# A fused two-layer backbone on one core: half-token mixer output, split scatter, first gate weights in spare units, a finer split of the elimination

## The diff under test

- The output projection, the residual, the second norm and the router's logits of layer 0 run by halves of 128 tokens, the second half of the tokens first. The gate, the gated y and their tiles move to other places in SBUF and PSUM.
- The scatter of an expert pair is issued in three parts: three tiles after the next pair's gather, three after its gate and up matmuls, two after the turning of its hidden activations.
- The first pair's gate weights, and no longer the second's, lie in the two spare units, and in layer 0 they are requested at the end of the last item. The unit that was loaded again once the first gate product was done is now filled before the pass begins, so the next request waits for the first up product.
- The selection matrix is built for the first pair's two experts and then for the others, and the turning of the gated selection moves from before the first gather to behind the first pair's gate and up matmuls.
- ScalarE copies the new state out of PSUM, and VectorE then updates the state from SBUF. TensorE no longer waits for it, nor for the bonus, at the top of an item.
- GpSimd takes 24, 31, 18, 18, 18, 24, 24 and 24 of the 31 substitution steps of the eight items instead of 24 of each.
- In a latent item the pairs of B and R are multiplied before the product with the inverse, and one of six block products of `n_pairs` is merged with another.

```diff
-SPLIT = 24
+SPLIT = (24, 31, 18, 18, 18, 24, 24, 24)
...
+                def first_gate():
                     if l == 1:
                         sp.wait_ge(v_ln, 8)
                         sp.wait_ge(sp_mm, VG)
-                    for e in range(2):
-                        fetch(0, e, 1, ahead_in, ahead[e])
-
+                        for e in range(2):
+                            fetch(0, e, 0, ahead_in, ahead[e])
+                        return
+                    sp.wait_ge(q3_ev, 2 * (NI - LAT0))
+                    for e, (done, n) in enumerate(((u_mm, 2 * NI), (y_mm, NI - LAT0))):
+                        sp.wait_ge(done, n)
+                        fetch(0, e, 0, ahead_in, ahead[e])
+
+                if l == 0:
+                    first_gate()
+                    sp.wait_ge(y_T, 2)
                 for j in ((1, 2, 0), (0, 1, 2))[l]:
                     if l == 0 and j == 0:
-                        second_gate()
-                        sp.wait_ge(o_mm, 8)
+                        sp.wait_ge(o_mm, 16)
                     for e in range(2):
                         n = U_EX[l] + 2 * j + e
                         if l == 1:
                             sp.wait_ge(*freed[n - RING])
-                        fetch(j, e, 0, loaded[n % RING])
+                        fetch(j, e, 1 if j == 0 else 0, loaded[n % RING])
                     if l == 1 and j == 0:
-                        second_gate()
+                        first_gate()
 
                 def stage(j, i):
 
 
-                    sp.wait_ge(used[j], 1 if j == 0 and i is THIRD else i)
+                    sp.wait_ge(used[j], i)
                     for e in range(2):
                         fetch(j, e, i, loaded[(U_EX[l] + 2 * j + e) % RING])
 
 
-                SECOND, THIRD = 1, 2
-                stage(0, THIRD)
-                for i in (SECOND, THIRD):
-                    stage(1, i)
-                    stage(2, i)
-                with sp.Fori(3, PAIRS) as i:
+                SECOND = 1
+                stage(1, SECOND)
+                stage(2, SECOND)
+                with sp.Fori(2, PAIRS) as i:
...
+                if n < LAST0:
+                    act.wait_ge(s_mm, n + 1)
+                    act.copy(W[:, 0:512], psum[:, 0:512]).then_inc(s_out, 1)
...
-                if lat(n) and n + 1 < NI:
-                    blocks_in(n + 1)
-                if n < LAST0:
-                    dve.wait_ge(s_mm, n + 1)
+                def state():
+                    dve.wait_ge(s_out, n + 1)
                     dve.wait_ge(dst, steps[0])
-                    more = psum[:, 1024:1536].rearrange("p (k c) -> p k c", c=HS)
+                    more = W[:, 0:512].rearrange("p (k c) -> p k c", c=HS)
                     f = bc(fac[n % 2], 2, [P, KT, HS])
                     if n < 2:
                         dve.tensor_tensor(S[d], more, f, ALU.mult).then_inc(s_ev, 1)
                     else:
                         link(dve.tensor_tensor(S[d], more, S[d], ALU.add))
                         dve.tensor_tensor(S[d], S[d], f, ALU.mult).then_inc(s_ev, 1)
+
                 if n + 2 < NI and lat(n + 2):
                     t = ITEMS[n + 2][1] - 2
                     dve.wait_ge(bon_mm, n + 2 - LAT0 + 1)
-                    dve.tensor_tensor(bonus[:, t, :], bonus[:, t, :], bank(3)[:, 0:16], ALU.add).then_inc(bon_ev, 1)
+                    dve.tensor_tensor(bonus[:, t, :], bonus[:, t, :], bank(1)[:, 0:16], ALU.add).then_inc(bon_ev, 1)
                     dve.wait_ge(bon_ev, n + 2 - LAT0 + 1)
+                if n + 1 < NI:
+                    blocks_in(n + 1)
+                if 1 < n + 2 < NI and not lat(n):
+                    blocks_out(n + 2)
+                if n < LAST0:
+                    state()
+                if n == NI - 1:
+                    gated(1)
...
+            def half_residual(t):
 
                 for m in range(KT):
-                    dve.wait_ge(s, q0 + (m // 2 * 2 + 2 if done else m // 2 + 1))
+                    dve.wait_ge(o_mm, m // 4 * 4 + 4 if t else 8 + m // 2 * 2 + 2)
+                    dve.scalar_tensor_tensor(out=xT[:, m, P * t:P * t + P], in0=mixed_at(t, m), scalar=modc[:, 0, 16 + m:17 + m, 0],
+                                             in1=xT[:, m, P * t:P * t + P], op0=ALU.mult, op1=ALU.add).then_inc(x_tile, 1)
+
+            def half_norm(t, scale):
+
+                cut = slice(P * t, P * t + P)
+                dve.wait_ge(n_rt, 4 - t)
+                link(dve.reciprocal(rs[:, cut], rs[:, cut]))
+                dve.wait_ge(x_tile, 8 * (2 - t))
+                for k in range(KT):
+                    dve.scalar_tensor_tensor(out=h2T[:, k, cut], in0=xT[:, k, cut], scalar=scale[:, k:k + 1], in1=rs[:, cut],
+                                             op0=ALU.mult, op1=ALU.mult).then_inc(n_m, 1)
+
+            for t in (1, 0):
+                half_residual(t)
+                half_norm(t, gs[:, 2, :])
...
+                for e in (slice(0, 2), slice(2, EXPERTS)):
+                    n = e.stop - e.start
+                    for t in range(NT):
+                        dve.tensor_tensor(e_s(pick, t, e), bc(rk[:, 16 * t + e.start:16 * t + e.stop], 2, [P, n, SLOTS]),
+                                          bc(iota[:, 0:SLOTS], 1, [P, n, SLOTS]), ALU.is_equal).then_inc(Q.picked, 1)
+                dve.wait_ge(Q.picked, 4)
...
-                if 1 <= n <= LAST0:
-                    pe.wait_ge(s_ev, n)
                 if lat(n - 1):
                     pe.wait_ge(q3_ev, 2 * nl)
-                if 1 <= n and n - 1 + 2 < NI and lat(n - 1 + 2):
-                    pe.wait_ge(bon_ev, n + 1 - LAT0 + 1)
...
+                    pe.wait_ge(m4_ev, n + 1)
+                    pairs(BTn, RTn, 2, 0, q3_mm)
+                    if n < LAST0:
+                        pe.wait_ge(bk_tok, 2 * n + 2)
+                    elif n + 1 < NI:
+                        pe.wait_ge(nr_ev, 2 * (n + 1) + 2)
+                    pairs(BTn, RTn, 4, 1, q3_mm)
...
             pe.wait_ge(wo_in, 32)
-            pe.wait_ge(yg_r, 4)
-            for m in range(8):
-                w = wo[m // 4].rearrange("p (k f) -> p k f", f=512)
-                product(bank(4 + m // 2)[:, T * (m % 2):T * (m % 2) + T], lambda k: w[:, k, P * (m % 4):P * (m % 4) + P],
-                        lambda k: ygT[:, k, :], KT).then_inc(o_mm, 1)
+            pe.wait_ge(yg_r, 1)
+            for m in range(7):
+                mixed(1, m)
+            turned_y(0, 4)
+            mixed(1, 7)
+            pe.wait_ge(yg_r, 2)
+            for m in range(4):
+                mixed(0, m)
+            half_norm(1)
+            pe.wait_ge(x_tile, 8)
+            for m in range(4, 8):
+                mixed(0, m)
+            half_logits(1)
+            pe.wait_ge(n_rt, 3)
+            half_norm(0)
+            half_tok(1)
+            half_logits(0).then_inc(lg_mm, 1)
+            half_tok(0)
...
+                if scattering:
+                    scattering(range(3, 6))
+                if q is FIRST:
+                    turn_gates(Q)
                 pe.wait_ge(Q.hidden, q + 1)
                 for k in range(FT):
                     mm = pe.transpose(bank(6)[:, P * k:P * k + P], he[:, P * k:P * k + P], ident)
                 mm.then_inc(Q.hidden_turned, 1)
+                if scattering:
+                    scattering(range(6, KT))
                 weights(2)
...
                 pe.wait_ge(ht_r, 4 * (l + 1))
-                turn_gates(Q)
-                gather(Q, 0, 4)
+                pe.wait_ge(Q.picked, 2)
+                gather(Q, 0, None)
                 expert_pair(l, Q, FIRST, weights(FIRST))
-                gather(Q, 1, 4)
-                scatter(Q, 0, 0, opening=True)
-                expert_pair(l, Q, SECOND, weights(SECOND))
+                gather(Q, 1, None)
+                pe.wait_ge(Q.given, 4)
+                first_out = lambda ms: scatter(Q, 0, 0, True, ms)
+                first_out(range(0, 3))
+                expert_pair(l, Q, SECOND, weights(SECOND), first_out)
                 with pe.Fori(2, PAIRS) as i:
-                    gather(Q, i, 4)
-                    scatter(Q, i - 1, i - 1)
-                    expert_pair(l, Q, i, weights(i))
+                    gather(Q, i, None)
+                    last_out = lambda ms: scatter(Q, i - 1, i - 1, False, ms)
+                    last_out(range(0, 3))
+                    expert_pair(l, Q, i, weights(i), last_out)
                 scatter(Q, PAIRS - 1, PAIRS - 1)
```

More of the change, by code:

```diff
@@ L811, in moe @@
                 Q = moe_s[l]
+                pair(Q, 0)
                 for b in range(4):
                     act.wait_ge(Q.turned, b + 1)
-                    act.copy(giveT[:, 2 * b:2 * b + 2, :], bank(4 + b).rearrange("p (a t) -> p a t", t=T)).then_inc(Q.given, 1)
-                with act.Fori(0, PAIRS) as i:
+                    act.copy(giveT[:, 2 * b:2 * b + 2, :], bank(b).rearrange("p (a t) -> p a t", t=T)).then_inc(Q.given, 1)
```

(127 more changed lines are left out.)

172 lines of the change are left out of this document (90 added, 82 removed).

## The computation

```python
    def step(s, inp):
        w_t, k_t, v_t, kk_t, a_t = inp[:5]
        sa = jnp.einsum('bhvk,bhk->bhv', s, kk_t)
        s = (s * w_t[:, :, None, :]
             - sa[..., None] * (kk_t * a_t)[:, :, None, :]
             + v_t[..., None] * k_t[:, :, None, :])
        y = None if r is None else jnp.einsum('bhvk,bhk->bhv', s, inp[5])
        return s, y
...
    y = ((y - mean) * lax.rsqrt(var + GN_EPS)).reshape(B, -1, D) * lnx_g + lnx_b + bonus.reshape(B, -1, D)
    out = (y.astype(h.dtype) * g) @ w_o
...
    for e in range(N_EXPERTS):
        he = jax.nn.silu(t @ w_gate[e]) * (t @ w_up[e])
        out = out + gates[:, e:e + 1] * (he @ w_down[e])
...
        x_lat = x_lat + gt1 * o_lat
        h_lat = ada_norm(x_lat, norm2_g[i], sh2, sc2)
```

## Where the time went without the edit

| what | value |
|---|---|
| median of three runs | 1495.91 us |
| profiled execution, its own time | 1500.45 us |
| its span | 1498.7 us |
| TensorE matmul busy | 1326.4 us, 89% |
| VectorE, ScalarE, GpSimd busy | 432.5, 370.7, 190.0 us |
| read from HBM | 317.94 MB |
| mean granted clock, share of full speed | 0.924 |

### One profiled run, no edit

How to read it: one execution, slowest core, us unless ns; L and a number is a source line. 1 busy time by engine, 2 the same in 40 slices (tenths; PEclk the granted TensorE clock), 3 DMA queues, 4 the chain that set the end, 5 groups by cost and what they waited for, 6 DMA issues and landing times.

```text
span 1498.7 us, 24077 instructions
## 1 busy us (share of the span) xinstructions
PE 1326.4 (89%) x10514; PEld 875.2 (58%) x10514; DVE 432.5 (29%) x868; ACT 370.7 (25%) x614; POOL 190.0 (13%) x425
## 2 busy tenths in 40 slices
PE   6699899987999798869999996789999969999996
PEld 4355446887988797764444543268447864445443
DVE  2501732377677436250000001020042050000003
ACT  4211143576555122131111110031120031111111
POOL 1000036266654330000000000000000000000000
PEclk9899799989699788869999999899999969999999
DMA  9973011000000300656899999795469718899992
GB/s 334 315 268 112 0 58 57 2 3 3 1 3 3 142 16 1 254 195 241 322 388 393 393 393 396 262 396 206 168 229 399 270 56 296 311 393 393 393 396 87
DMA packets 140875, 320.34 MB, mean 214 GB/s; under 512 B 6960, under 2 KB 8288, under 8 KB 140272
## 3 DMA queue, kind: packets, MB, share of 16 engines
q1 hardware_dynamic: 140288, 318.79, 57.7%
q0 software_dynamic: 64, 0.07, 0.1%
q10 hardware_dynamic: 432, 0.14, 0.0%
HBM read 317.94 MB, written 1.05 MB: 213 GB/s over the span
## 4 chain that ended last, share of the span: by engine, by line
PE 70%; DMA 9%; DVE 8%; POOL 3%; SPq 3%; ACT 3%; issue 3%; ACTq 0%; DVEq 0%; POOLq 0%
PE psum L1850 14%; PE psum L1376 12%; PE psum L1862 6%; PE psum L1480 4%; PE psum L1917 4%; PE psum L1954 4%; PE psum L1826 4%; PE psum L1834 3%; DMA arena<-in_ex_w_up 3%; DMA arena<-in_ex_w_down 3%; PE psum L1565 2%; PE psum L1391 2%; PE psum L1540 2%; POOL arena L334 2%; POOL arena L331 2%
## 5 line engine op out<-in xcount | busy, mean ns | idle before, releaser
L1850 PE MATMUL psum<-arena 128*64 128x512 f32 x1088 | 239.5, 597 | 18.6 <-DMA arena<-in_ex_w_down 15.5
L1376 PE MATMUL psum<-arena 128*128 128x512 f32 (+1 forms) x560 | 190.1, 501 | 1.4 <-DVE arena L1160 1.4
L1850 PEld LDWEIGHTS psum<-arena 128*64 128x64 f32 x1088 | 77.1, 138 | 171.2 <-issue 150.8
L1376 PEld LDWEIGHTS psum<-arena 128*128 128x128 f32 x560 | 108.9, 196 | 78.0 <-issue 69.8
L1862 PE MATMUL psum<-arena 128*64 128x512 f32 x544 | 122.2, 601 | 16.0 <-ACT arena L808 10.0
L1301 DVE TENSOR_TENSOR arena<-arena,psum 128x512 f32<-128x512 f32 x17 | 11.7, 687 | 356.9 <-PE psum L1850 356.9
L331 POOL TENSOR_TENSOR arena<-arena 128x31 f32<-128x31 f32 (+5 forms) x192 | 84.2, 439 | 83.9 <-DVE arena L1071 69.5
L1862 PEld LDWEIGHTS psum<-arena 128*64 128x64 f32 x544 | 45.5, 138 | 81.8 <-issue 81.8
L334 POOL TENSOR_TENSOR arena<-arena 128x31 f32<-128x31 f32 (+5 forms) x192 | 89.0, 464 | 15.0
L1826 PEld LDWEIGHTS psum<-arena 128*128 128x128 f32 x544 | 66.2, 202 | 14.2 <-issue 11.4
L1826 PE MATMUL psum<-arena 128*128 (+1 forms) x544 | 69.4, 289 | 1.8 <-ACT arena L814 1.4
(11 more groups left out here) (279 smaller groups left out, 1653.0 us busy)
## 6 DMA issues: line engine op xcount, KB each, us to landing
arena<-in_ex_w_up SPq DMA_DIRECT2D x34, 2048.0 KB, 18.0
arena<-in_ex_w_down SPq DMA_DIRECT2D x34, 2048.0 KB, 19.0
arena<-in_ex_w_gate SPq DMA_DIRECT2D x34, 2048.0 KB, 15.3
arena<-in_w_mod SPq DMA_DIRECT2D x24, 2048.0 KB, 11.9
arena<-in_sg_w_in SPq DMA_DIRECT2D x8, 2048.0 KB, 19.8
arena<-in_sg_w_out SPq DMA_DIRECT2D x4, 2048.0 KB, 21.2
arena<-in_rw_wk SPq DMA_DIRECT2D x2, 2048.0 KB, 20.7
arena<-in_rw_wv SPq DMA_DIRECT2D x2, 2048.0 KB, 8.5
```

The costliest lines, as they stand in the source:

```text
L1376: mm = pe.matmul(dest, lhs(i), rhs(i), start=(i == 0), stop=(i == k - 1))
L1850: mm = pe.matmul(bank(4 + j)[SLOTS * e:SLOTS * e + SLOTS, :], xs[:, k, SLOTS * e:SLOTS * e + SLOTS], w[2 * j + e][:, FFN * k:FFN * k + FFN ...
```

## Measured

New time over old: 0.9663, so faster.

The kernel after the change takes 1449.74 us, the median of four runs (1447.68 to 1451.40). The kernel before took 1498.20 us in the same comparison (1492.78 to 1511.55). The ratio is 0.9663, with a 95% interval from 0.9597 to 0.9729, so the kernel is 3.4% faster.

The account below looks back on a forecast made before the run. It took the substitution and TensorE's wait to bound the recurrence, a serial passage the handover, and weights the passes: 12 us recurrence + 20 us first pass + 2 us second = 34 us, giving 1462 us, between 1444 and 1481 us.

Parts of the forecast that it names:

- the projection by token halves: Between recurrence and first gate product: half the projection runs while VectorE normalises the other half, 16 us.
- The selection and the turning: Before the first gather: selection and turning that leave its way give 8 to 9 us more.
- The step that failed: Expert passes, weight-bound: transfers resume 7 us later; first keeps about 20 of 25 us, second 2 of 8 to 9.
- the 25 us: First expert pass: it starts about 25 us earlier than the recurrence alone would let it.
- The recurrence: All items before the output projection: 12 us saved on the whole.
- Three context items: Recurrence: 18 substitution steps on GpSimd, the others on VectorE, 2 to 3 us less in each item.
- Three latent items: Recurrence: TensorE no longer waits behind substitution and state update on VectorE, about 2 us in each item.
- The way to the other side: Items and both passes: VectorE bounds the items, later DMA restart eats earlier starts; about 1500 us, slower by little.
- the handover and the first pass together: From the recurrence's end through the first expert pass: about 20 us kept of a 25 us earlier start.
- the second pass's start: Second expert pass: 8 to 9 us of earlier start nearly all given back, counted as 2 us.

## Afterwards

### Why the prediction was right

The forecast was 1462 us, faster, between 1444 and 1481 us; the kernel takes 1449.74 us. The direction held, and the gain is 48.5 us where 34 us were forecast. The places of the gains were the right ones; one step about the expert passes failed, and two terms were mis-sized. Stretches below are read from the two profiled executions, whose spans differ by 53.0 us.

- **The main cause** is the shorter handover from the last item of the recurrence to the first gate product of the first expert pass: 116.0 us before and 87.0 us after, which is 29.1 us of the 53.0. The forecast had 24 to 25 us for it, of which 16 us were to come from the projection by token halves. When the output projection was made to wait for both token halves again, the kernel took 1463.95 us, 14.2 us more, and TensorE stood idle for 11.3 us while VectorE normalised the second half.
- **The selection and the turning** that left the way of the first gather were put at 8 to 9 us. With them put back in both passes the first gate products came 7.8 and 6.8 us later by this edit, and the kernel took 1463.30 us, 13.6 us more. The size was nearly right. The rest of the handover, some 7 us, was not run by itself. In the trace VectorE now scales the y of the first finished half 12.7 us behind the start of the 32 matmuls with the last item's inverse, ahead of that item's last masks, where it did so 27.7 us behind them before.
- **The step that failed** was that the weights' stream, which resumes 7 us later in a pass, would eat 5 of the 25 us in the first pass and nearly all of the 8 to 9 us in the second. The passes are as long as before: 313.7 us before and 314.4 us after from the first gate product to the gating MLP, and 262.4 us both times for the second. The forecast took the whole pass as bound by its weights, from a DMA share of 1.04 late in it and from 20.06 us of transfer of up weights in the chain of waits. The end of the first pass was: TensorE waited 15.5 us for the down weights of an extra pair there. The rest was not. The 20.06 us are the length of the transfer, for which TensorE waited 0.5 us; its pairs followed each other every 30.5 us without waiting for weights until the seventh, with 13.1 us in all of waits for VectorE and ScalarE. The stream itself had room, as it paused for units of SBUF that TensorE still used (a DMA share of 0.54 from 720 to 730 us). When it resumed later it paused less and moved the first pass's weights in 250.6 us instead of 257, which is most of the 7 us.
- **How much the restart costs** was measured in the second pass. With the old order of the units put back there alone the kernel took 1444.33 us and the pass 259.6 us instead of 262.4, so the later restart costs about 3 us and not 7. With the scatter in one piece the kernel took 1451.05 us and the second pass 263.8 us. The split scatter brings TensorE's side down from 30.5 to 28.8 us a pair, after which the stream, at 31.9 us a pair, is the bound from the fourth pair on. Together the two edits leave the length of a pass as it was. That the two cancel so closely was in no step of the forecast, which gave the split scatter nothing and the restart too much.
- **The recurrence** was put at 12 us and saved 16.6 us. Its parts were wrong in opposite directions. Three context items were to give 2 to 3 us each, and the stretch of the context items got 1.2 us shorter in all. Three latent items were to give 2 us each and gave 14.8 us together. With only TensorE's wait for the state put back, 7.6 of these came back and the kernel took 1453.54 us. The forecast saw this wait, and priced it too low; what the copy on ScalarE and the other order of the products gave of the rest was not run. It was right that steps of the substitution are dearer on GpSimd: with 24 steps for it in every item the kernel took 1457.80 us. But the context items as a whole lose elsewhere what the split brings, and why stays open.
- **The way to the other side**, that VectorE becomes the bound of the items and the restart eats the earlier starts, for about 1500 us, did not happen. Only its second half showed, with those 3 us.

Against the forecast of 34 us, the handover and the first pass together gave 28.4 us in place of 20, the second pass's start gave 8.0 us in place of 2, and the recurrence 16.6 us in place of 12. These make up the 53.0 us between the spans.

### What to carry to other kernels

A transfer in the chain of waits counts with its whole length, so before a stage is called bound by its weights, read how long the engine waited for each transfer, and where in the stage: here 20 us of transfer stood for 0.5 us of idle time in one pair of experts, while an extra pair at the end of the pass waited 15.5 us. Ask as well whether the stream ever paused for want of a free buffer; if it did, starting it later can cost less than the delay, as here. Where a long serial step (here a group norm on VectorE, 11 us) separates two TensorE stages, cut it and the stage behind it by rows, and let one half's matmuls cover the other half's vector work. When a stage stands near two bounds, price each edit on both sides: filling TensorE's gaps and delaying the stream cancelled here, and the fastest kernel that ran, at 1444.33 us, fills the gaps and lets the second pass's stream resume early.

### What the runs showed of the hardware

Each kernel has a long stretch in the context items in which TensorE runs at half its clock although the profile shows it busy all the time. Its length and place move with small changes: about 34 us in the kernel after (from 277 us), 27 us in the kernel before (from 376 us), and 20 us in the kernel with TensorE's wait for the state put back (from 282 us). Windows of the kernel after and then of the kernel before; the clock is the third figure from the end:

```profile
270.00:280.00 10.00, 7.13 (x206) 6.56 (x206) 5.30 (x19) 3.89 (x7) 4.56 (x10) 0.84 0.01 3
280.00:310.00 30.00, 30.00 (x260) 28.86 (x261) 9.67 (x17) 12.37 (x16) 0.61 (x1) 0.50 0.00 1
```

```profile
376.00:403.00 27.00, 27.00 (x283) 25.54 (x275) 21.23 (x37) 13.42 (x17) 22.16 (x42) 0.51 0.01 2
```

Between 270 and 280 us, when the clock of the kernel after fell (0.84 on the mean), TensorE was busy for 7.1 of 10 us. From 280 to 310 us the clock stood at 0.50, which is 1.2 of 2.4 GHz, for 30 us of unbroken work. A group of 32 matmuls took 7.02 us in it (3.71 us at full clock). The distance from the first to the second item, which holds this stretch, is 42.2 us in the kernel after, and the next one is 30.5 us. The Trainium skill's page "TensorE: Matmul & The Clock Gate", in Part 1, "The HAM clock gate", says that the gate switches between these two rates, that throttled is the default state and that activity releases it. The windows at 0.50 and 1.00 agree with the two rates. That activity releases it does not fit the 30 us in which the profile shows TensorE busy all the time at half clock, and there the measurement decides. What held the clock down was not tested.

The operations of GpSimd's substitution take up to three times as long while VectorE works on two large operands from SBUF. Timelines of the kernel after, GpSimd and then VectorE:

```profile
329.39 0.40 POOL L331 TENSOR_TENSOR arena<-arena 128x120 f32<-128x120 f32 x1
...
330.34 1.28 POOL L331 TENSOR_TENSOR arena<-arena 128x133 f32<-128x133 f32 x1
```

```profile
327.82 2.05 DVE L1077 TENSOR_SCALAR arena<-arena 128x128 f32<-128x128 f32 x4
329.90 1.44 DVE L1079 TENSOR_TENSOR arena<-arena 128x1024 f32<-128x1024 f32 x1
```

An operation of a step takes 0.40 us beside VectorE's TENSOR_SCALAR and 1.28 us beside its TENSOR_TENSOR of 1.44 us. From 328 to 342 us five such operations took 1.28 to 1.31 us, all beside VectorE instructions of 1.44 us on 128x1024 elements, and the others 0.40 to 0.45 us. The Trainium skill's "GPSIMD Engine Reference", section "8. Key points", says that GpSimd shares its SBUF interfaces with VectorE and that the two contend when a VectorE instruction has two SBUF inputs; this trace agrees, with 1.28 us against 0.40 us.
